# Five low halves of weight splits: the engine that makes them

## The chip, the cores and the metric

One Trainium2 chip, 8 cores, one program on all of them. The metric is the device time in microseconds of the slowest of the 8 cores. The kernel before was timed three times; the median counts.

## The reference, cut to what matters

One layer of a hybrid decoder: 512 prompt tokens (64 of them owned by each core) and 8 sequences of 8 new tokens (one sequence for each core, with 32 pages of cached keys and values behind it). All in float32:

```
h    = rmsnorm(x) * (1 + sc1) + sh1          # sc, sh, ga from silu(c) @ w_ada
q, k, v, z, xbc, dt = split(h @ w_in)
att  = differential attention (prompt: causal; sample: over the pages)
ssd  = Mamba-2 branch of xbc, dt, gated by z
x    = x + ga1 * (concat(att, ssd) @ w_out)
h2   = rmsnorm(x) * (1 + sc2) + sh2
x    = x + ga2 * (relu(h2 @ w_up)**2 @ w_down)
y    = rmsnorm(x) * g_final
```

For this change one thing counts: every product with a weight matrix (w_in, w_out, w_up, w_down) is made from three products of rounded parts. A weight w is split in a high half (w rounded to the format of the fast float32 matmul) and a low half (w minus the high half), the activations likewise, and high x high, high x low and low x high are summed.

## The kernel before, in words

The weights come as a stream of 1 MB blocks of 128 x 2048 (`STREAM`), each of which goes into a place of a ring (five places, one spare, three more late in the kernel). SyncE issues these transfers in order (L417), each as soon as the block that held its place has been used. Blocks of w_ada are used as they come. Each of the others (`WIDE`) is split first: ScalarE writes the high half into one of five buffers (`split_high`, L309, the instruction at L319) and counts up `w_high`; then the low half is written over the block itself by a subtraction of two operands in SBUF (`split_low`, L326, the instruction at L329).

Each engine walks through the same written order of items, `MIDDLE`, then `MIXERS`, then `TAIL`. VectorE makes the low half of a block ahead of the item before the one that uses it, or, in `MIXERS`, at items of its own. Five of the low halves are made by GpSimd instead (`BY_POOL`, L150): those of the first block of x, of the blocks 1 and 2 of w_out, and of the blocks 0 and 1 of w_up. These count up a semaphore of their own, and TensorE waits for one or the other before it uses a block (`parts`, L371).

GpSimd's own queue holds little else: after the low half of the first block of x it issues the gathers of the key and value pages (L448), two groups of four ahead, later ones each when TensorE has used the group whose buffer they take (`pages_used`), and the small loads of the attention bias (L453, L457); behind the last gather stand the four other low halves in a row, and behind these the stores of the states (L465).

The items round the change, in the order of the engines:

- The preparation of h in two halves on VectorE and ScalarE (L1107 and L1108 make the gain `g`, L1119 and L1123 the rounded parts of h), then item `("dt", 0)` on VectorE (four short instructions, L1173 to L1179) and on TensorE (48 matmuls), then `("x", 0)` on TensorE, the first item that needs a split block (L538, L539).
- In `MIXERS`: item `("turn_vs", 0)` (L1254), the low half of w_out's block 0, then `("gate", 0)` on VectorE (L1340 to L1343), `("ssd", 0)` (L1349), `("mix", 1)` (L1138: low half of the turned rows), `("norm", 0)` (L1373 to L1375, then two short instructions on ScalarE), `("mix", 0)` (L1382 four times, and then TensorE turns the rows, L574), the low half of block 3, and `("gain", 0)` (L1359).
- In `TAIL`: items `("out", 0)` to `("out", 3)`. VectorE adds the result of w_out to the rows (`add_rows`, L1391 and L1392, two of each for the blocks 0 and 1, again for 2 and 3), multiplies by a gain (L1408), turns a mean (L1412), and then norms the rows (L1418), after which TensorE turns them and begins with w_up. ScalarE, in the same order, makes the high halves of w_up's block 0 at item `("out", 0)` and of block 1 at `("out", 1)`, each when w_out's block 0 or 1 has been used, since they take the same buffers.

Of the kernel before, what the change touches and what calls it, by code (L numbers as in the profile page):

```python
# [82 lines left out]
    ("tok", 0), ("tok", 1), ("att", 3), ("att_w", 2), ("pv", 4), ("tok", 2), ("tok", 3), ("turn_v", 3), ("tok", 4), ("att_w", 3), ("pv", 5), ("att_v", 0),  # L83
    ("att_t", 2), ("z", 0), ("seg", 0), ("att_v", 1), ("att_t", 3), ("decay", 0), ("pv", 6), ("state", 0), ("turn_vs", 0), ("split", 0), ("split", 1),
    ("att_v", 2), ("y", 0), ("pv", 7), ("att_v", 3), ("gate", 0), ("pv", 8), ("squares", 0), ("pv", 9), ("o", 0), ("ssd", 0), ("mix", 1), ("split", 2),
    ("norm", 0), ("split", 3), ("out_s", 0), ("mix", 0), ("low", 3), ("gain", 0), ("out_s", 1), ("out_s", 2), ("out_s", 3),
# [62 lines left out]
TURNS = [i for i in MIDDLE + MIXERS if i[0].startswith("turn") or i[0] == "pv" and i[1] <= GROUPS]  # L149
BY_POOL = [FIRST[i] for i in (("x", 0), ("out", 1), ("out", 2), ("up", 0), ("up", 1))]  # L150
PROJ = [i for i in MIDDLE if i[0] in ("own", "x", "k", "v", "dt")]
# [19 lines left out]
def program(nc, a, o, scratch):  # L171
    ctx = ExitStack()
    with ctx:
        sems = {}

        def S(name):
            if name not in sems:
                sems[name] = ctx.enter_context(nc.semaphore(name))
            return sems[name]
# [108 lines left out]
        def slot(n):  # L288
            k = PLACE[n]
            return ring[:, k * SLOT:(k + 1) * SLOT] if k < SLOTS else vtk_f[:, :] if k == SPARE else at(more[k - SLOTS], SLOT)  # L290
# [30 lines left out]
        def lowered(n):  # L321

            mine = [i for i in WIDE if (i in BY_POOL) == (n in BY_POOL)]
            return S("w_low_pool" if n in BY_POOL else "w_low"), mine.index(n) + 1

        def split_low(eng, unit, n):  # L326
            s = WIDE.index(n)
            eng.wait_ge(S("w_high"), s + 1)
            unit.tensor_tensor(slot_r(n), slot(n), high_of(s)[0], ALU.subtract).then_inc(lowered(n)[0], 1)  # L329

# [96 lines left out]
        def _(pool):  # L427
# [9 lines left out]
            pool.wait_ge(S("idx_ready"), 1)  # L437

            arrived(pool, FIRST["x", 0])
            split_low(pool, nc.gpsimd, FIRST["x", 0])  # L440
            for g in range(2 * GROUPS):

# [18 lines left out]

            for n in BY_POOL[1:]:
                split_low(pool, nc.gpsimd, n)
            pool.wait_ge(S("state_ready"), 2)
# [584 lines left out]
        def _(v):  # L1049
# [91 lines left out]
            for item in MIDDLE + MIXERS:  # L1141
                kind, n = item
                if item in DENSE:
                    for s in next_slots(item):
                        split_low(v, nc.vector, s)
                if item in TURNS and kind != "pv":
# [23 lines left out]
                elif kind == "dt":  # L1170

                    v.wait_ge(S("sums_ps"), 1)
                    L(v.memset(xp[:, :, 0:3], 0.0))  # L1173
# [170 lines left out]
                elif kind == "ssd":  # L1344
# [7 lines left out]
                    v.memset(small[:, 61:62], 0.0).then_inc(S("mix_ready"), 1)  # L1352
                elif item in (("split", 0), ("low", 3)):
                    split_low(v, nc.vector, FIRST["out", n])
                elif kind == "gain":
# [38 lines left out]
            for item in TAIL:  # L1394
                kind, k = item
                if item != ("out", 3):
                    for s in next_slots(item):
                        if s not in BY_POOL:
                            split_low(v, nc.vector, s)
                if kind == "out" and k % 2 == 1:  # L1400
# [13 lines left out]
                    else:  # L1414
# [7 lines left out]
                        for s in next_slots(item):  # L1422
                            split_low(v, nc.vector, s)
                if item == ("up", 0):
# [127 lines left out]
```

## Time and profile before

| | |
|---|---|
| median of 3 runs | 397.19 us (396.44 to 397.51) |
| the profiled execution | 399.38 us |
| its span, slowest core (core 5) | 397.8 us |
| spans of the other cores | 389.4 to 394.8 us |
| PE busy | 336.3 us (85%) |
| DVE busy | 231.3 us (58%), 335 instructions |
| ACT busy | 176.7 us (44%) |
| POOL busy | 101.6 us (26%), 91 instructions |

A page line such as `L329 DVE TENSOR_TENSOR ring_r<-ring,high_r ... x19 | 47.0, 2481 | 15.8 ...` reads: line 329 of the kernel, VectorE, what it writes and reads, 19 instructions, 47.0 us busy in all, 2481 ns each on the mean, and 15.8 us in which the engine sat idle just before them. PE is TensorE, DVE is VectorE, ACT is ScalarE, POOL is GpSimd, SP is SyncE.

### The profile page before, as it was taken

What the parts mean: (1) busy time and instruction counts of PE and PEld (TensorE: products, weight loads), DVE (VectorE), ACT (ScalarE), POOL (GpSimd) and SP (SyncE); (2) the same over time, 40 slices, a digit from 0 to 9 for tenths busy, and PEclk for the clock granted to TensorE, in tenths of its full rate; (3) what the DMA queues carried; (4) which work ended last, traced back from release to release, by engine and by line L of the source; (5) the groups of instructions that cost most, each with busy time, mean ns of one, the idle gap of its engine ahead of it and who ended that gap; (6) DMA issues with size and microseconds to landing.
All of it is one profiled execution on the core that took longest, in us unless ns stands there. A gap on an engine that the chain in (4) does not pass through costs nothing.

```text
span 397.8 us, 7559 instructions; the slowest of 8 cores (389.4 to 397.8 us)
## 1 busy us (share of the span) xinstructions
PE 336.3 (85%) x2862; PEld 274.1 (69%) x2862; DVE 231.3 (58%) x335; ACT 176.7 (44%) x239; POOL 101.6 (26%) x91
## 2 busy tenths in 40 slices
PE   1866788989995999999999599749539999999993
PEld 0723466867773766679886476439429999999992
DVE  2036564878777243154224413874969877869872
ACT  1413145515467233135522225241346789785741
POOL 1000485004464305350234335340901000000000
PEclk9975789999998799999999857957758999999997
DMA  7999999887989996996437943530914999999900
GB/s 173 315 330 349 310 333 257 310 302 234 331 261 302 316 339 218 320 309 255 143 111 223 257 130 91 179 154 5 367 52 126 358 320 339 343 344 332 405 30 30
DMA packets 18582, 98.49 MB, mean 248 GB/s; under 512 B 3735, under 2 KB 3996, under 8 KB 9076
## 3 DMA queue, kind: packets, MB, share of 16 engines
q1 hardware_dynamic: 12708, 79.98, 60.0%
q0 software_dynamic: 5840, 18.04, 14.7%
q8 instruction: 23, 0.38, 0.4%
q14 instruction: 11, 0.09, 0.1%
HBM read 96.87 MB, written 1.14 MB: 246 GB/s over the span
## 4 chain that ended last, share of the span: by engine, by line
PE 60%; DVE 14%; DMA 11%; issue 7%; ACT 4%; POOL 2%; SPq 1%; DVEq 1%; ACTq 0%; POOLq 0%
PE bank L546 27%; PE bank L538 8%; PE bank L539 8%; DMA ring<-in_weights 5%; PE bank L482 4%; DMA pages<-in_pages_k,idx 3%; DMA pages<-in_pages_v,idx 3%; ACT arena L828 2%; POOL pages L448 2%; DVE ring_r L329 2%; PE bank L656 2%; PE bank L567 2%; DVE arena L1392 2%; PE bank L745 1%; DVE arena L1408 1%
## 5 line engine op out<-in xcount | busy, mean ns | idle before, releaser
L546 PE MATMUL bank<-high_r,arena_r 128*72 128x256 f32 (+1 forms) x352 | 67.3, 293 | 2.6 <-DVE arena_r L1138 2.6
L546 PE MATMUL bank<-ring_r,arena_r 128*72 128x256 f32 (+1 forms) x216 | 62.7, 290 | 0.0
L538 PE MATMUL bank<-arena_r,high_r 128*128 128x260 f32 x224 | 59.7, 288 | 1.8 <-DVE ring_r L329 1.8
L539 PE MATMUL bank<-arena_r,high_r 128*128 128x260 f32 x224 | 58.4, 282 | 0.8 <-issue 0.8
L329 DVE TENSOR_TENSOR ring_r<-ring,high_r 128x2048 fp32r<-128x2048 f32 x19 | 47.0, 2481 | 15.8 <-ACT high_r L319 15.8
L448 POOL DMA_INDIRECT pages<-in_pages_k,idx x32 | 36.9, 1154 | 65.4 <-PE bank L656 58.5
L546 PE MATMUL bank<-pages_r,arena_r 128*72 128x256 f32 x288 | 52.0, 282 | 0.0
L319 ACT ACTIVATE high_r<-ring 128x2048 fp32r<-128x2048 f32 x22 | 41.7, 1905 | 21.7 <-PE bank L546 15.4
L546 PEld LDWEIGHTS bank<-high_r,arena_r 128*72 128x72 f32 (+1 forms) x352 | 48.0, 150 | 4.3 <-issue 4.3
L828 ACT ACTIVATE arena<-bank 128x260 f32<-128x260 f32 (+8 forms) x54 | 23.9, 474 | 58.1 <-PE bank L539 27.0
L538 PEld LDWEIGHTS bank<-arena_r,high_r 128*128 128x128 f32 x224 | 42.2, 188 | 7.8 <-issue 7.7
L448 POOL DMA_INDIRECT pages<-in_pages_v,idx x32 | 32.1, 1003 | 57.2 <-PE bank L567 41.1
L828 ACT ACTIVATE arena<-arena 128x523 f32<-128x523 f32 (+6 forms) x44 | 25.1, 583 | 44.9 <-DVE arena L1392 20.6
L539 PEld LDWEIGHTS bank<-arena_r,high_r 128*128 128x128 f32 x224 | 42.1, 188 | 0.3 <-issue 0.3
L546 PEld LDWEIGHTS bank<-pages_r,arena_r 128*72 128x72 f32 x288 | 37.7, 144 | 0.1
L546 PEld LDWEIGHTS bank<-ring_r,arena_r 128*72 128x72 f32 (+1 forms) x216 | 32.3, 149 | 0.0
L482 PE MATMUL bank<-ring,cT 128*2 128x256 f32 x368 | 29.0, 442 | 1.4 <-DMA ring<-in_weights 1.4
L546 PE MATMUL bank<-arena_r 128*72 128x256 f32 x112 | 29.7, 279 | 0.0
L539 PE MATMUL bank<-arena_r,ring_r 128*128 128x260 f32 x96 | 27.1, 282 | 0.4 <-issue 0.4
L538 PE MATMUL bank<-arena_r,ring_r 128*128 128x260 f32 x96 | 27.1, 282 | 0.0
L329 POOL TENSOR_TENSOR ring_r<-ring,high_r 128x2048 fp32r<-128x2048 f32 x3 | 13.9, 4625 | 46.7 <-ACT high_r L319 46.7
L1092 DVE COPY part<-bank 128x512 f32<-128x512 f32 x12 | 8.3, 688 | 27.7 <-PE bank L488 16.9
(257 smaller groups left out, 572.1 us busy)
## 6 DMA issues: line engine op xcount, KB each, us to landing
ring<-in_weights SPq DMA_DIRECT2D x56, 1024.0 KB
arena<-in_weights SPq DMA_DIRECT2D x12, 1024.0 KB, 10.1
vtk<-in_weights SPq DMA_DIRECT2D x4, 1024.0 KB
arena<-in_x_feat SPq DMA_DIRECT2D x2, 1040.0 KB, 9.4
arena<-in_gains SPq DMA_DIRECT2D x2, 288.0 KB
pages<-in_pages_k,idx POOLq DMA_INDIRECT x32
pages<-in_pages_v,idx POOLq DMA_INDIRECT x32
near<-bias_table POOLq DMA_DIRECT2D x2, 192.0 KB, 7.1
```

The costliest lines, as they stand in the source:

```text
L319: nc.scalar.activation(out, slot(n), ACT.Copy).then_inc(S("w_high"), 1)
L329: unit.tensor_tensor(slot_r(n), slot(n), high_of(s)[0], ALU.subtract).then_inc(lowered(n)[0], 1)
L448: pool.indirect_dma_start(pages[:, g % 2, q * TP:(q + 1) * TP], None, src, bass.IndirectOffsetOnAxis(idx[:, page:page + 1], 0))\
L482: ins = mm(bk[4][r:r + 2, cols], cT[:, 2 * f:2 * f + 2], w[:, f, :], start=(f < 4), stop=(f >= 4 + 2 * biased))
L538: mm(b0[0:m, 0:HF], w_[:, f, c0:c0 + m], x[:, f, 0:HF], start=st, stop=en)
L539: ins = mm(b1[0:m, 0:HF], w_[:, f, c0:c0 + m], x[:, f, HF:T], start=st, stop=en)
L546: ins = mm(out, x_[:, f, m0:m0 + m], w_[:, j, :], start=start and j == 0 and k == 0, stop=stop and j == len(fs) - 1 and k == 2)
L567: ins = mm(bk[6][32 * h:32 * h + 32, 0:VD], pT[0:m, g % 2, q * P + 32 * h:q * P + 32 * h + 32], v_, start=(g == 0 and q == 0), stop=(g == ...
L656: ins = mm(bk[5][32 * h:32 * h + 32, :], qcur[:, h, :], src[:, :, h, :], start=True, stop=True)
L828: return nc.scalar.activation(out, in_, f, **kw)
L1092: v.tensor_copy(part[:, :], bk[4][:, :]).then_inc(S("part_sb"), 1)
L1392: return v.tensor_tensor(xown[0:OWN, cols], xown[0:OWN, cols], mix[0:OWN, cols], ALU.add)
```

## The change

`BY_POOL` goes, and the semaphore `w_low_pool` with it: VectorE makes every low half, in the order of the stream. The low half of x's first block is made at the head of VectorE's item `("dt", 0)`, behind the preparation of h. Those of w_out's blocks 0, 1, 2 are made at items `("low", 0)`, `("low", 1)`, `("low", 2)`, which stand right behind ScalarE's items `("split", 0)`, `("split", 1)`, `("split", 2)`; so block 2's stands ahead of `("norm", 0)`. Those of w_up's blocks 0 and 1 are made at the heads of `("out", 0)` and `("out", 1)`, ahead of `add_rows`. GpSimd waits for the high half of x's first block ahead of its gathers, where it made the low half before.

```diff
-    ... ("turn_vs", 0), ("split", 0), ("split", 1),
-    ("att_v", 2), ... ("ssd", 0), ("mix", 1), ("split", 2),
+    ... ("turn_vs", 0), ("split", 0), ("low", 0), ("split", 1), ("low", 1),
+    ("att_v", 2), ... ("ssd", 0), ("mix", 1), ("split", 2), ("low", 2),
     ("norm", 0), ("split", 3), ("out_s", 0), ("mix", 0), ("low", 3), ("gain", 0), ...
-BY_POOL = [FIRST[i] for i in (("x", 0), ("out", 1), ("out", 2), ("up", 0), ("up", 1))]
...
         def lowered(n):
-            mine = [i for i in WIDE if (i in BY_POOL) == (n in BY_POOL)]
-            return S("w_low_pool" if n in BY_POOL else "w_low"), mine.index(n) + 1
+            return S("w_low"), WIDE.index(n) + 1
...
-            arrived(pool, FIRST["x", 0])
-            split_low(pool, nc.gpsimd, FIRST["x", 0])
+            pool.wait_ge(S("w_high"), 1)
             for g in range(2 * GROUPS):
...
-            for n in BY_POOL[1:]:
-                split_low(pool, nc.gpsimd, n)
             pool.wait_ge(S("state_ready"), 2)
...
                 elif kind == "dt":
+                    split_low(v, FIRST["x", 0])
                     v.wait_ge(S("sums_ps"), 1)
...
-                elif item in (("split", 0), ("low", 3)):
-                    split_low(v, nc.vector, FIRST["out", n])
+                elif kind == "low":
+                    split_low(v, FIRST["out", n])
...
             for item in TAIL:
                 if item != ("out", 3):
                     for s in next_slots(item):
-                        if s not in BY_POOL:
-                            split_low(v, nc.vector, s)
+                        split_low(v, s)
```

## Rows read from the trace of the kernel before

**Rows 1.** The page's fourth part: who holds the chain that ended last.

```profile
PE 60%; DVE 14%; DMA 11%; issue 7%; ACT 4%; POOL 2%; SPq 1%; DVEq 1%; ACTq 0%; POOLq 0%
```

**Rows 2.** The view of one line, L329: ns min/median/max, first and last start.

```profile
L329 DVE TENSOR_TENSOR ring_r<-ring,high_r x19: 2282/2291/5961, 79.0 to 378.3; 128x2048 fp32r<-128x2048 f32 x19
L329 POOL TENSOR_TENSOR ring_r<-ring,high_r x3: 4530/4548/4798, 45.0 to 279.4; 128x2048 fp32r<-128x2048 f32 x3
```

**Rows 3.** POOL's timeline, whole kernel: start, us, engine, line.

```profile
44.98 4.55 POOL L329 TENSOR_TENSOR ring_r<-ring,high_r 128x2048 fp32r<-128x2048 f32 x1 [35.09 <-ACT high_r L319]
49.70 1.03 POOL L448 DMA_INDIRECT pages<-in_pages_k,idx  x1 [0.17 <-issue]
...
247.21 4.53 POOL L329 TENSOR_TENSOR ring_r<-ring,high_r 128x2048 fp32r<-128x2048 f32 x1
263.22 4.53 POOL L329 TENSOR_TENSOR ring_r<-ring,pages_r 128x2048 fp32r<-128x2048 f32 x1 [11.48 <-ACT pages_r L319]
279.36 4.80 POOL L329 TENSOR_TENSOR ring_r<-ring,high_r 128x2048 fp32r<-128x2048 f32 x1 [11.61 <-ACT high_r L319]
284.10 4.70 POOL L329 TENSOR_TENSOR arena_r<-arena,high_r 128x2048 fp32r<-128x2048 f32 x1
```

**Rows 4.** The view of one line, for L1107, L1382 and L1408 on DVE.

```profile
L1107 DVE TENSOR_SCALAR g<-modT x2: 173/1308/2444, 32.7 to 47.1; 128x8 f32<-128x8 f32 x2
...
L1382 DVE SCALAR_TENSOR_TENSOR arena<-qtok,small,rowp x4: 336/338/3089, 264.8 to 268.3; 72x128 f32<-72x128 f32 x4
...
L1408 DVE TENSOR_TENSOR arena<-arena,modbc x2: 687/2743/4799, 284.5 to 291.6; 72x512 f32<-72x512 f32 x2
```

**Rows 5.** DVE's timeline from 40 us to 292 us.

```profile
55.64 0.08 DVE L1173 MEMSET arena<- 128x24 f32 x1
...
247.94 5.96 DVE L329 TENSOR_TENSOR ring_r<-ring,high_r 128x2048 fp32r<-128x2048 f32 x1
253.82 0.68 DVE L1340 TENSOR_TENSOR arena<-bank,toko 72x512 f32<-72x512 f32 x1
...
261.75 0.68 DVE L1373 COPY qtok<-bank 72x512 f32<-72x512 f32 x1
...
279.66 0.41 DVE L1391 TENSOR_TENSOR arena<-bank,modbc 72x256 f32<-72x256 f32 x1
280.18 4.26 DVE L1392 TENSOR_TENSOR arena<-arena 72x256 f32<-72x256 f32 x1
...
289.69 0.42 DVE L1391 TENSOR_TENSOR arena<-bank,modbc 72x256 f32<-72x256 f32 x1
```

**Rows 6.** PE's timeline: the first matmul of x, the last ones of y.

```profile
56.59 0.29 PE L538 MATMUL bank<-arena_r,high_r 128*128 128x260 f32 x1
...
250.17 1.25 PE L758 MATMUL bank<-arena 72*72 72x64 f32 x16
```

**Rows 7.** ACT's timeline: the high halves of w_out 2, w_up 0, w_up 1.

```profile
261.18 1.90 ACT L319 ACTIVATE pages_r<-ring 128x2048 fp32r<-128x2048 f32 x1
...
277.30 1.92 ACT L319 ACTIVATE high_r<-ring 128x2048 fp32r<-128x2048 f32 x1 [7.06 <-PE bank L546]
279.12 1.90 ACT L319 ACTIVATE high_r<-arena 128x2048 fp32r<-128x2048 f32 x1
```

**Rows 8.** DVE's and POOL's timelines at 114 us.

```profile
114.37 2.29 DVE L329 TENSOR_TENSOR ring_r<-ring,high_r 128x2048 fp32r<-128x2048 f32 x1 [0.99 <-ACT high_r L319]
...
114.43 3.06 POOL L448 DMA_INDIRECT pages<-in_pages_k,idx  x1 [0.27 <-issue]
```

**Rows 9.** The list of waits: us in total, times, longest.

```profile
PE bank L656 <- DMA pages<-in_pages_k,idx: 3.8, 1, 3.8
```

**Rows 10.** Cores: span and mean granted clock.

```profile
core 5: 397.8 us, clock 0.895
```

**Rows 11.** One stretch, of core 4, then of core 5: busy us (instructions), granted clock.

```profile
227.00:250.00 23.00, 20.42 (x214) 14.38 (x213) 12.38 (x19) 9.35 (x17) 14.28 (x9) 0.99 0.51 157
...
227.00:250.00 23.00, 23.00 (x144) 16.18 (x136) 6.57 (x10) 7.29 (x10) 10.36 (x9) 0.65 0.40 120
```

More of the change, by code:

```diff
@@ L83 @@
     ("tok", 0), ("tok", 1), ("att", 3), ("att_w", 2), ("pv", 4), ("tok", 2), ("tok", 3), ("turn_v", 3), ("tok", 4), ("att_w", 3), ("pv", 5), ("att_v", 0),
-    ("att_t", 2), ("z", 0), ("seg", 0), ("att_v", 1), ("att_t", 3), ("decay", 0), ("pv", 6), ("state", 0), ("turn_vs", 0), ("split", 0), ("split", 1),
-    ("att_v", 2), ("y", 0), ("pv", 7), ("att_v", 3), ("gate", 0), ("pv", 8), ("squares", 0), ("pv", 9), ("o", 0), ("ssd", 0), ("mix", 1), ("split", 2),
+    ("att_t", 2), ("z", 0), ("seg", 0), ("att_v", 1), ("att_t", 3), ("decay", 0), ("pv", 6), ("state", 0), ("turn_vs", 0), ("split", 0), ("low", 0), ("split", 1), ("low", 1),
+    ("att_v", 2), ("y", 0), ("pv", 7), ("att_v", 3), ("gate", 0), ("pv", 8), ("squares", 0), ("pv", 9), ("o", 0), ("ssd", 0), ("mix", 1), ("split", 2), ("low", 2),
     ("norm", 0), ("split", 3), ("out_s", 0), ("mix", 0), ("low", 3), ("gain", 0), ("out_s", 1), ("out_s", 2), ("out_s", 3),
@@ L321, in lowered, with split_low @@
         def lowered(n):
-            mine = [i for i in WIDE if (i in BY_POOL) == (n in BY_POOL)]
-            return S("w_low_pool" if n in BY_POOL else "w_low"), mine.index(n) + 1
-        def split_low(eng, unit, n):
+            return S("w_low"), WIDE.index(n) + 1
+        def split_low(v, n):
             s = WIDE.index(n)
-            eng.wait_ge(S("w_high"), s + 1)
-            unit.tensor_tensor(slot_r(n), slot(n), high_of(s)[0], ALU.subtract).then_inc(lowered(n)[0], 1)
+            v.wait_ge(S("w_high"), s + 1)
+            nc.vector.tensor_tensor(slot_r(n), slot(n), high_of(s)[0], ALU.subtract).then_inc(S("w_low"), 1)
         def next_slots(item):
@@ L1397, in _ @@
                     for s in next_slots(item):
-                        if s not in BY_POOL:
-                            split_low(v, nc.vector, s)
+                        split_low(v, s)
                 if kind == "out" and k % 2 == 1:
@@ L1422, in _ @@
                         for s in next_slots(item):
-                            split_low(v, nc.vector, s)
+                            split_low(v, s)
                 if item == ("up", 0):
```

## The prediction

> **What bounds the kernel now.** I read the chain of waits first. TensorE holds 60% of it and VectorE 14% [rows 1]; GpSimd, whose work this change takes away, holds next to nothing by name. So the change can't pay through GpSimd's own time. It can pay, or cost, only where VectorE stands in the chain, and the question is what VectorE does there. I went on to the view of line L329, which makes the low halves. On VectorE one takes 2.29 us as a rule and 5.96 us once; on GpSimd it takes 4.5 to 4.8 us [rows 2]. The one long one on VectorE was the clue. It starts at 247.94 and ends at 253.90 [rows 5]; GpSimd's pass over w_out's block 1 lasts from 247.21 to 251.74 [rows 3]. 251.74 and 2.2 make 253.94: VectorE stood still for as long as GpSimd worked, and then needed its usual time.
>
> Then I looked for VectorE instructions far above their own least duration, line by line. There is one for each of GpSimd's five passes, and each ends just after the pass does:
>
> - L1107, 8 columns wide, takes 0.17 us the first time and 2.44 the second, from 47.1 to 49.56 [rows 4]; GpSimd's pass ends at 49.53 [rows 3].
> - L329 takes 5.96, as above.
> - The first of the four L1382 takes 3.09 instead of 0.34, from 264.8 to 267.9 [rows 4]; the pass ends at 267.75 [rows 3].
> - L1392 takes 4.26 and ends at 284.44 [rows 5]; the pass ends at 284.16 [rows 3].
> - L1408 takes 4.80 instead of 0.69 and ends at 289.34 [rows 4]; the next pass ends at 288.80 [rows 3].
>
> L1391 ran at 279.66 inside the fourth pass and took its usual 0.41: one of its operands is a PSUM bank [rows 5]. So an instruction of VectorE that reads and writes SBUF alone waits until GpSimd's pass is over. The Trainium skill (SBUF — State Buffer, "SBUF: two separate sides") states it as an exclusive lock on the port pair that the two engines share, held for a whole instruction, the loser blocked in full. The five rows agree with it.
>
> All five stalled instructions stand on the way to the end. This, and not the 23 us that GpSimd works, is what the change is about.
>
> **The change part by part.** Times are those of core 5, the slowest [rows 10]. A low half on VectorE costs 2.29 us, and the next instruction starts 2.21 after its start, as the ends overlap a little; a turn from one engine to another costs about 0.1.
>
> *A. Block 0 of x.* L1107 loses its stall: 2.44 - 0.17 = 2.27, or some 1.9 if a part of it stays as delay to the next instruction. The preparation of h, at whose end L1173 starts at 55.64 [rows 5], then ends at about 53.4 to 53.8. The low half now stands behind it and lasts until 55.7 to 56.1. TensorE's first matmul of x, which waited for h and dt alone and started at 56.59 [rows 6], now waits for the low half and starts at 55.7 to 56.1: a gain of 0.5 to 0.9, and I take 0.7. The short instructions of dt behind it move back by nothing that counts, as VectorE then waits for x until 64. The gathers start at 45.0 and not at 49.70 [rows 3]. What can spoil this: the new low half falls among gathers. At 114 us a low half and a gather started within 0.1, and the gather took 3.06 while the low half took its 2.29 [rows 8]: here VectorE wins and the gather loses 2.1 at most, less than the 4.7 by which it is early. On the way from 56 to the end TensorE waits for gathers as well, 3.8 us once for keys [rows 9]; each of these is released by TensorE itself, so the wait moves with it. The bounds: nothing arrives (0), or, in a core where GpSimd's pass ended before L1107 could stall, the low half is added and the gain becomes a loss of 2.21 less the 0.95 that TensorE was behind VectorE, +1.3. Below, the whole stall, -2.3.
>
> [...]
>
> *B. Blocks 0 and 1 of w_out.* The stalled low half of block 0 loses 3.7, the one of block 1 is added behind it. Both high halves are ready by then. 247.94 + 2.21 + 2.21 = 252.36, so the gate (L1340) starts at 252.4 and not at 253.82 [rows 5]; what it waits for on TensorE ends at 251.42 [rows 6]. -1.4. (On a core where TensorE is earlier, L1341 stalled instead, and the sum comes out within 0.2 of this.)
>
> *C. Block 2 of w_out.* Here the place is worse than before. VectorE is through with L1138 at 261.8, must wait for the high half until 261.18 + 1.90 = 263.08 [rows 7], and then makes the low half: norm (L1373) starts at 263.16 + 2.21 = 265.37 and not at 261.75 [rows 5], +3.6. Everything to the first L1382 shifts by as much, from 264.8 to 268.4. But the four L1382 then take 1.1 (0.34 for the last, and from start to start 0.26, as the last one started 0.4 behind the end of the first with two between) and not 3.9 (264.8 to 268.3, and 0.34 [rows 4]), -2.8. Together +0.85. ScalarE's high half of block 3 moves by 3.6 too and ends about 0.5 ahead of the turned rows that ScalarE is to round next; low half 3 follows about 0.9 later and is still over 1 us ahead of its use. If that cover is gone it is 0.5 more.
>
> *D. Blocks 0 and 1 of w_up.* At the heads of out 0 and out 1, VectorE now waits for ScalarE. The first high half starts at 277.30 and ends at 279.22, the second at 281.02 [rows 7]. Low halves: 279.3 to 281.5, 281.5 to 283.7. Queued behind them are the adds, and behind these ScalarE's squares, L1408, the norm of the rows and TensorE. The first L1391 started at 278.8 (the row is the second, at 279.66 [rows 5]; ahead of it stand one L1391 and one L1392 of about 0.42 each) and now starts at 283.7: +4.9. From the first L1391 to the start of L1408 is, without a stall, 1.9 (289.69 to 291.6 [rows 4, 5]); L1408 takes 0.69, and L1412 and the next L1391 start 0.35 later. So the second pair of adds starts at 283.7 + 1.9 + 0.7 + 0.35 = 286.65 and not at 289.69 [rows 5]. -3.0. Nothing behind it waits for GpSimd.
>
> The sum: -0.7 - 1.4 + 0.85 - 3.0 = -4.3 us. The profiled execution took 399.38, 1.6 more than its span, and would take 395.1. It lies 2.2 above the median of the three runs; I take the difference from the median: 397.19 - 4.3 = 392.9.
>
> Core 5 is late by one thing more: in the stretch from 227 to 250 TensorE got a clock of 0.65 on core 5, mostly the lower of its two levels, and did 144 matmuls, where core 4 got 0.99 and did 214 [rows 11]. It comes behind a wait for value pages, which this change shifts and doesn't shorten. I leave it as it is.
>
> **The rivals.**
>
> *The early part turns to a loss.* If the low half of x isn't covered by the stall that goes, A is +1.3 and not -0.7, and the time is 394.9. For it speaks that the stall differs with where L1107 falls in the pass; against it the slowest core's full 2.27.
>
> *The clock eats it.* TensorE restarts from gaps at about 269 and 297, and C makes the gap ahead of 269 longer by 0.85. Where the clock stays low, a third of the work of a stretch is lost (144 against 214 [rows 11]); over the 10 us from 269 to 279 that is 3.3, and 1 more behind 297. 392.9 + 4.3 = 397.2, no change. Against it: D shortens the other gap by 3.
>
> *The low stretch goes away.* If shifted timing spares core 5, and every core like it, the low clock at 227, the 70 matmuls that core 5 was behind in 23 us (23 x 70 / 214 = 7.5 us at most, some 7 with what is idle anyway) come back: 397.2 - 4.3 - 7 = 386. Nothing in the change aims at it.
>
> *The stalls aren't GpSimd's.* This is the slower side. If VectorE's long instructions were long for another reason at these places, VectorE would keep them and carry five low halves more: A +1.3, B +2.2, C +3.6, D +4.9, together +12: 409. It decides at one point, L1408: under 1 us or 4.8. Five ends that agree with five passes within 0.55 us, and the L1391 with its PSUM operand, speak against it. The milder form is that VectorE waits longer for ScalarE at out 1; D turns into a loss only if the high halves are over 3.0 later than now.
>
> **How the numbers follow.** Forecast 0.62 (391.4 to 394.4: half a microsecond for each of A, C and D, which don't all go one way, and the spread of the runs, 1.1), early loss 0.15, clock 0.09, low stretch gone 0.07, slower 0.07 between its two forms. The range 390.8 to 395.4 takes the first two with the bounds of A. A measurement here tells 0.3%, about 1.2 us, from no change: faster 0.62 + 0.15 + 0.07 and a little of the clock's case, 0.86; same 0.08; slower 0.06.
>
> **What would show it.** In the changed kernel's profile: no DVE instruction above its kind's usual time (L1107 at 0.17, L1382 at 0.34, L1392 at 0.42, L1408 at 0.69); first matmul of x 0.5 to 0.9 earlier on core 5, a little later where L1107 never stalled; the gate 1.4 earlier against `turn_vs`; 3.6 us more from L1138 to L1373, but only 0.85 more to TensorE's turn; VectorE idle for about 2 us ahead of the two low halves of w_up, and 3.0 less from the end of w_out's block 1 to the second pair of adds. The prediction is wrong if one of these stalls stays, if ScalarE's high halves come later than now, or if the granted clock in the stages behind 262 falls.

## The result, and the profile after

The kernel after takes 391.35 us (median of 4 runs, 390.35 to 392.4), the kernel before, run beside it, 396.81 (4 runs, 396.07 to 397.51). The ratio is 0.9863, with a 95% interval of 0.983 to 0.9896: 5.5 us faster. Forecast were 392.9, or -4.3: the measured time lies in the stated range of 390.8 to 395.4, near its fast end and just outside the 391.4 to 394.4 of its main case.

The profiled execution took 390.35 us. From its page: the span, the line of VectorE's work in the second part, and the fourth part.

```profile
span 388.8 us, 7559 instructions; the slowest of 8 cores (381.6 to 388.8 us)
...
PE 61%; DVE 13%; DMA 11%; issue 7%; ACT 5%; SPq 1%; POOL 1%; DVEq 1%; ACTq 0%; POOLq 0%
...
L327 DVE TENSOR_TENSOR ring_r<-ring,high_r 128x2048 fp32r<-128x2048 f32 x22 | 50.1, 2290 | 22.3 <-ACT high_r L318 22.3
```

The shares of the chain [rows 1] hardly moved: 5 us out of 398 don't show there. VectorE has five low halves more and is busy 225.2 us where it was 231.3, since a stalled instruction counts as busy. All low halves now take 2290 ns on the mean; the 5961 of before [rows 2] is gone.

The view of one line, for three of the lines that were stalled: ns min/median/max, first and last start (lines are numbered some five lower in the kernel after; L1101 was L1107, L1377 was L1382, L1402 was L1408).

```profile
L1101 DVE TENSOR_SCALAR g<-modT x2: 171/172/172, 32.6 to 47.4; 128x8 f32<-128x8 f32 x2
...
L1377 DVE SCALAR_TENSOR_TENSOR arena<-qtok,small,rowp x4: 341/342/348, 261.3 to 262.1; 72x128 f32<-72x128 f32 x4
...
L1402 DVE TENSOR_TENSOR arena<-arena,modbc x2: 689/689/689, 279.6 to 282.6; 72x512 f32<-72x512 f32 x2
```

Beside [rows 4], the longest of each kind fell from 2.44 to 0.17, from 3.09 to 0.35, from 4.80 to 0.69.

One instruction of VectorE was not held by a pass of GpSimd. The timeline of core 5 before:

```profile
263.33 0.68 DVE L1375 TENSOR_REDUCE small<-ztok 72x4 f32<-72x512 f32 x1
```

It reads and writes SBUF alone and starts 0.1 into GpSimd's pass over w_out's block 2 (263.22 to 267.75 [rows 3]), yet it takes the 0.68 that it takes without one; the first L1382, which starts behind it, is held until the pass ends. It is the same on all eight cores of the kernel before.

VectorE's timeline of core 5, the slowest here too: start, us, engine, line.

```profile
53.53 2.29 DVE L327 TENSOR_TENSOR ring_r<-ring,high_r 128x2048 fp32r<-128x2048 f32 x1
55.78 0.08 DVE L1168 MEMSET arena<- 128x24 f32 x1
...
241.94 0.67 DVE L1249 COPY qtok<-bank 8x512 f32<-8x512 f32 x1
242.54 4.47 DVE L327 TENSOR_TENSOR ring_r<-ring,high_r 128x2048 fp32r<-128x2048 f32 x2
246.94 0.67 DVE L1335 TENSOR_TENSOR arena<-bank,toko 72x512 f32<-72x512 f32 x1
...
254.22 0.46 DVE L1132 TENSOR_TENSOR arena_r<-bank,arena_r 128x288 fp32r<-128x288 f32 x1 [1.20 <-ACT arena_r L822]
256.02 2.29 DVE L327 TENSOR_TENSOR ring_r<-ring,pages_r 128x2048 fp32r<-128x2048 f32 x1 [1.34 <-ACT pages_r L318]
258.23 0.68 DVE L1368 COPY qtok<-bank 72x512 f32<-72x512 f32 x1
...
261.29 1.14 DVE L1377 SCALAR_TENSOR_TENSOR arena<-qtok,small,rowp 72x128 f32<-72x128 f32 x4 [0.79 <-ACT small L822]
262.56 0.06 DVE L1380 MEMSET small<- 128x1 f32 x1
...
273.33 2.29 DVE L327 TENSOR_TENSOR ring_r<-ring,high_r 128x2048 fp32r<-128x2048 f32 x1 [5.45 <-ACT high_r L318]
275.54 2.28 DVE L327 TENSOR_TENSOR arena_r<-arena,high_r 128x2048 fp32r<-128x2048 f32 x1
277.75 0.41 DVE L1386 TENSOR_TENSOR arena<-bank,modbc 72x256 f32<-72x256 f32 x1
...
280.68 0.42 DVE L1386 TENSOR_TENSOR arena<-bank,modbc 72x256 f32<-72x256 f32 x1
```

GpSimd's first gather and the last one before its small loads, TensorE's first matmul of x, ScalarE's high half of w_up 0, from the same core's timelines:

```profile
45.29 1.03 POOL L444 DMA_INDIRECT pages<-in_pages_k,idx  x1 [34.72 <-ACT high_r L318]
...
54.02 2.62 POOL L444 DMA_INDIRECT pages<-in_pages_k,idx  x1 [0.27 <-issue]
...
55.97 0.36 PE L532 MATMUL bank<-arena_r,high_r 128*128 128x260 f32 x1 [1.34 <-DVE ring_r L327]
...
271.31 1.92 ACT L318 ACTIVATE high_r<-ring 128x2048 fp32r<-128x2048 f32 x1 [7.33 <-PE bank L540]
```

From these rows and those of before I cut core 5's span into stages, and did the same on every core. The pages come in eight groups of keys and eight of values. The stages end, in this order, at: the first matmul of x; TensorE's first use of the fourth group of keys, of the sixth, and of the fourth group of values; the turned sample values (L1249, before L1254); the gate (L1335); the memset behind the four L1377 ("mix ready"); the second pair of adds; the end.

| stage, us | before, core 5 | after, core 5 | before, mean of 8 | after, mean of 8 |
|---|---|---|---|---|
| to the first matmul of x | 56.59 | 55.97 | 56.36 | 55.54 |
| to the fourth group of keys | 61.30 | 59.90 | 60.34 | 60.02 |
| to the sixth group of keys | 31.54 | 30.28 | 30.55 | 29.20 |
| to the fourth group of values | 66.79 | 66.77 | 66.78 | 66.78 |
| to the turned values | 31.12 | 29.02 | 27.97 | 26.13 |
| to the gate | 6.48 | 5.00 | 5.59 | 5.00 |
| to mix ready | 15.00 | 15.62 | 15.98 | 15.62 |
| to the second pair of adds | 20.87 | 18.12 | 20.76 | 18.11 |
| to the end | 108.1 | 108.1 | | |

On core 5 the four places of the change give -0.62 - 1.48 + 0.62 - 2.75 = -4.23. The span fell by 9.0, from 397.8 to 388.8. The other 4.8 lie between 56 and 242 us, where no instruction was changed. The median of the slowest core fell by 5.5 only: which core is slowest, and by how much, changes from one execution to the next. So two questions went to the chip: whether the stalls are what was said, and what the untouched stretch gained from. In the experiments the few executions of the first chip that were slow on one die are left out, and on the second and third chip, where cores 0 to 3 got a lower clock in nearly all executions of every kernel, that of before too, the means over whole executions are of cores 4 to 7 alone.

### The profile page after: what moved, and what is told of

The parts are those of the page before. It is cut to its first block, busy times and chain, and to the rows that moved or that the text cites. A ratio compares the mean times of both kernels' runs of the same rounds, so it can differ in the third digit from the quotient of the medians.

```text
span 388.8 us, 7559 instructions; the slowest of 8 cores (381.6 to 388.8 us)
## 1 busy us (share of the span) xinstructions
PE 334.7 (86%) x2862; PEld 275.4 (71%) x2862; DVE 225.2 (58%) x340; ACT 176.8 (45%) x239; POOL 81.1 (21%) x86
## 4 chain that ended last, share of the span: by engine, by line
PE 61%; DVE 13%; DMA 11%; issue 7%; ACT 5%; SPq 1%; POOL 1%; DVEq 1%; ACTq 0%; POOLq 0%
PE bank L540 26%; PE bank L532 9%; DMA ring<-in_weights 9%; PE bank L533 8%; PE bank L476 4%; DVE ring_r L327 3%; ACT arena L822 2%; DMA pages<-in_pages_v,idx 2%; PE bank L561 2%; PE bank L650 2%; ACT high_r L318 1%; PE bank L510 1%; PE bank L693 1%; PE bank L739 1%; PE bank L702 1%
## 5 line engine op out<-in xcount | busy, mean ns | idle before, releaser
L532 PE MATMUL bank<-arena_r,high_r 128*128 128x260 f32 x224 | 60.6, 291 | 5.3 <-DVE ring_r L327 5.3
L327 DVE TENSOR_TENSOR ring_r<-ring,high_r 128x2048 fp32r<-128x2048 f32 x22 | 50.1, 2290 | 22.3 <-ACT high_r L318 22.3
L444 POOL DMA_INDIRECT pages<-in_pages_k,idx x32 | 39.6, 1236 | 98.3 <-PE bank L650 56.8
L533 PE MATMUL bank<-arena_r,high_r 128*128 128x260 f32 x224 | 59.3, 286 | 0.0
L532 PEld LDWEIGHTS bank<-arena_r,high_r 128*128 128x128 f32 x224 | 42.9, 191 | 11.0 <-issue 11.0
L444 POOL DMA_INDIRECT pages<-in_pages_v,idx x32 | 32.0, 1001 | 55.5 <-PE bank L561 39.3
L533 PEld LDWEIGHTS bank<-arena_r,high_r 128*128 128x128 f32 x224 | 42.8, 191 | 0.0
L476 PE MATMUL bank<-ring,cT 128*2 128x256 f32 x368 | 27.0, 421 | 1.9 <-DMA ring<-in_weights 1.9
L327 DVE TENSOR_TENSOR ring_r<-ring,pages_r 128x2048 fp32r<-128x2048 f32 x10 | 22.8, 2289 | 5.3 <-ACT pages_r L318 5.3
```

The lines of the kernel that those rows point to most:

```text
L327: nc.vector.tensor_tensor(slot_r(n), slot(n), high_of(s)[0], ALU.subtract).then_inc(S("w_low"), 1)
L444: pool.indirect_dma_start(pages[:, g % 2, q * TP:(q + 1) * TP], None, src, bass.IndirectOffsetOnAxis(idx[:, page:page + 1], 0))\
L476: ins = mm(bk[4][r:r + 2, cols], cT[:, 2 * f:2 * f + 2], w[:, f, :], start=(f < 4), stop=(f >= 4 + 2 * biased))
L532: mm(b0[0:m, 0:HF], w_[:, f, c0:c0 + m], x[:, f, 0:HF], start=st, stop=en)
L533: ins = mm(b1[0:m, 0:HF], w_[:, f, c0:c0 + m], x[:, f, HF:T], start=st, stop=en)
```

## The experiments

They ran in three sets of four kernels, each set on a chip of its own, with the kernel before between them. Means over cores have their standard error. A kernel is compared with the kernel before of its own chip. Times of single stages are from the one profile of each kernel and, where nothing else is said, means of its eight cores.

| kernel | against before (slowest core) | mean over the cores |
|---|---|---|
| before, first chip | 1 | 393.03 ± 0.27 |
| `again` | 0.9801 (0.9748 to 0.9855) | 386.76 ± 0.54 |
| `a_only` | 0.9939 (0.9904 to 0.9974) | 390.94 ± 0.35 |
| `bcd_only` | 0.9869 (0.981 to 0.9927) | 389.57 ± 0.17 |
| `late` | 0.9823 (0.9762 to 0.9884) | 387.30 ± 0.64 |
| before, second chip | | 392.30 ± 0.40 |
| `late2` | | 391.02 ± 0.49 |
| `x0_late` | | 390.01 ± 0.20 |
| `low2_late` | | 384.29 ± 0.65 |
| `adds_first` | | 382.93 ± 0.73 |
| before, third chip | | 391.75 ± 0.49 |
| `again2` | | 386.94 ± 0.19 |
| `adds_first2` | | 383.38 ± 0.34 |

**The change in halves.** `again` is the kernel after; `a_only` moves x's block alone, `bcd_only` the other four alone. Both have this edit, with another list:

```diff
+BY_POOL = [FIRST[i] for i in (("out", 1), ("out", 2), ("up", 0), ("up", 1))]   # bcd_only: (("x", 0),)
...
-        def split_low(v, n):
+        def split_low(v, n, unit=None):
+            if (n in BY_POOL) != (unit is not None):
+                return
```

> The changed kernel once more, as the measure for the three runs beside it on the same chip. Against before: T1 (only the stalls that go and the low halves that come, worked out in the prediction) expects -4.3 us; T2 (something more is won between 56 and 240 us, where the change touches nothing but the start of the page gathers) expects -5 to -6, and a median core that gains more than the slowest. Either way the stages on each core: first matmul of x about -0.8 on the mean, item turn_vs to gate 4.4 longer than a bare copy, L1138 to norm 4.0, w_up's first high half to the second pair of adds 9.4.

> Only part A: x's block 0 is lowered by VectorE and the gathers start at 45; the other four low halves stay on GpSimd. T1: -0.7 against before (first matmul of x 0.6 to 0.9 earlier on the mean of the cores, and no more than that at turn_vs). T2 (the early gathers win more on the way): -1.5 to -2.5, with turn_vs 3 us or more earlier on the mean.

> The four late low halves on VectorE, x's block 0 on GpSimd as before. T1: -1.4 + 0.85 - 3.0 = -3.6 against before, all of it behind turn_vs, nothing ahead of it. T2: the same -3.6, so that the whole change is better than this by 1.5 us or more. If the stalls were not GpSimd's, it would be +11.

Measured on the mean of the cores: -6.3 for all, -2.1 ± 0.4 for x alone, -3.5 ± 0.3 for the other four, and the two add up to -5.6, within their errors of the whole. (Theory 2, T2 in the expectations, had the slowest core gain less than the mean; it gained more, 2.0%.) The four later blocks give what the prediction had for them (-1.4 + 0.85 - 3.0 = -3.55), and in the trace of `bcd_only` all of it lies behind the turned values: 38.85 us from there to the second pair of adds, where before has 42.32. The part of x gives more than its 0.7: the unforeseen gain comes with it.

A part of that is A itself. Core 5 was no good measure of the stall of L1107: on the eight cores before it took between 0.49 and 3.83, 2.69 on the mean, and 2.80 in `bcd_only`. The first matmul of x comes at 56.36 and 57.13 on the mean of the cores in these two profiles, and at 55.15 to 56.08, 55.5 on the mean, in the eleven profiles with x's low half at the head of dt. So A is about 1.2 on the mean of the cores, and not 0.7. Of the 2.1 some 0.9 ± 0.5 is left. (From one profile to the next the same kernel differs by half a microsecond here: 55.54 after, 56.00 in `again`, where 0.8 less than before was expected and 0.4 came.)

**Is it when the gathers start?** With x's block gone from GpSimd its gathers start at 45.3 and not at 49.7 [rows 3]. `late` and `late2` are the kernel after with one wait more, so that the gathers start at 49.6 to 53.4 us again, as before or a little later, while everything else stays.

```diff
             pool.wait_ge(S("w_high"), 1)
+            pool.wait_ge(S("h_low"), 6)
             for g in range(2 * GROUPS):
```

> The changed kernel, but GpSimd also waits until six blocks of the low half of h are made (about 50 us), so that the gathers start where they started before the change, 5 us later than in the changed kernel. T1: the same time as the changed kernel within 0.3 us. T2: 1 to 2 us slower than the changed kernel, with turn_vs later on the mean.

> The same kernel as in the run late, since that one left it open. In the first profiles the stretch from the end of the fourth group of value pages to item turn_vs took over 28.5 us at a low granted clock on 2 of 8 cores of the changed kernel, 1 of 8 and 2 of 8 where the gathers start at 45, and on 4, 4 and 5 of 8 where they start at 50. T1 (that is chance): mean of all core spans as in the changed kernel within 0.7 us, and that stretch long on 1 to 3 cores of 8. T2 (it hangs on the early gathers): 1.5 us more than the changed kernel, and the stretch long on 4 or more.

On the totals the two disagree. `late` is 0.5 above `again` on its chip, less than the errors. `late2` is only 1.3 ± 0.6 under before on its own, where the kernel after is 4.8 under before on the third chip. And on the first chip `late`, whose gathers start as late as those of `bcd_only`, is still 2.3 ± 0.7 faster than `bcd_only`: there x's low half paid as much with late gathers as `a_only` gained with early ones. The traces tell more. GpSimd's and TensorE's timelines of core 7 of `late2`:

```profile
54.33 2.79 POOL L445 DMA_INDIRECT pages<-in_pages_k,idx  x1 [0.27 <-issue]
...
65.40 0.62 PE L477 MATMUL bank<-ring,cT 128*2 128x256 f32 x3 [1.70 <-issue]
67.40 0.41 PE L483 MATMUL bank<-bada,cst 8*2 8x128 f32 x4 [1.38 <-issue]
```

And TensorE's timeline of core 5 before, inside its first x:

```profile
60.79 0.28 PE L539 MATMUL bank<-arena_r,high_r 128*128 128x260 f32 x1 [0.83 <-issue]
...
61.55 0.28 PE L539 MATMUL bank<-arena_r,ring_r 128*128 128x260 f32 x1 [0.35 <-issue]
```

These are gaps in which TensorE waits for nothing that the profile shows; all lie near the end of the last of the eight gathers or up to 3 us behind it (it ends at 64.4 in the first case, at 59.5 in the second). I counted the cores with such a gap of 0.4 us or more behind the first matmul of x and up to 76 us. With gathers that start between 48.3 and 53.4: 3 of 8 before, 2 in `bcd_only`, 4 in `late`, 4 in `late2`, 13 of 32 in all. With gathers that start between 44.0 and 47.9: none of 80, in ten profiles. From the first matmul of x to the fourth group of keys it is 61.46 (`late`) and 62.32 (`late2`) on the mean, 60.02 and 59.95 in the two first profiles of the kernel after. Before it is 60.34, and 61.30 on its slowest core. So the added wait costs 1.4 to 2.4 on the mean in this stage, and the kernel before, whose gathers start earlier than in `late` and `late2`, loses 0.3 there on the mean and 1.4 on its slowest core. What TensorE lacks in the gaps isn't shown.

The second place is the stretch that ends at the turned values, of which the prediction said that nothing in the change aims at it. It has two lengths. In the windows view (busy us and count of PE, PEld, DVE, ACT, POOL; granted clock) of core 1 and core 2 after:

```profile
215.00:240.00 25.00, 22.32 (x142) 15.98 (x142) 6.73 (x13) 7.29 (x10) 7.88 (x9) 0.66 0.41 117
```

```profile
215.00:240.00 25.00, 20.67 (x210) 14.71 (x212) 14.29 (x25) 10.61 (x18) 11.17 (x12) 1.00 0.70 210
```

TensorE has the higher of its two levels (2.4 GHz) all the time in the second, mostly the lower one (1.2 GHz) in the first, as in [rows 11]. A core is through in some 22 to 27.8 us, at clocks of 0.86 and up as a rule, or in 28.5 to 32.4 at 0.68 to 0.78, mostly 0.73. Of the long kind there were:

| gathers start | profiles | cores with the long kind |
|---|---|---|
| about 50 | before, `bcd_only`, `late`, `late2` | 4, 4, 5, 4: 17 of 32 |
| about 45 | after, `again`, `a_only`, `x0_late`, `low2_late`, `adds_first`, `undo_d`, `adds_first2`, `again2`, `probe` | 2, 1, 2, 1, 2, 2, 2, 1, 1, 2: 16 of 80 |

`bcd_only` and `late` differ in who makes x's low half and both have many; `x0_late` and the kernel after differ in when x is ready and both have few. What goes with the count is when the gathers start; `late2` was run to ask just this, and its 4 is what T2 expected. The evidence has a weak place: the profile of `late` is of the slowest of its six executions (390.8 on the mean of its cores, where the table has 387.3), so its 5 may be more than is usual for it. A long stretch costs its core about 5 us, and with eight cores in a run it is the slowest that counts. Why a start 4.4 us earlier, 170 us ahead, changes the odds is not shown by any run, and that it is the cause of the gain is not shown either, since the totals of the first chip speak against it.

**The place of x's low half.**

```diff
                 elif kind == "dt":
-                    split_low(v, FIRST["x", 0])
                     v.wait_ge(S("sums_ps"), 1)
...
+                    split_low(v, FIRST["x", 0])
```

> The changed kernel with the low half of x's block 0 behind the four short instructions of item dt on VectorE and not ahead of them, so that TensorE's first matmul of x comes 2.1 us later while the gathers stay early. If a shift ahead of x is handed on in full and nothing else counts: +2.1 on the changed kernel. If the early gathers are what wins (T2), it is still 1 us or more better than the kernel with x's block on GpSimd (bcd_only), though its first matmul of x is later than there.

The idle time of TensorE ahead of x is 3.66 to 3.81 us on the eight cores, and 0.84 to 1.35 in the kernel after, so x starts 2.3 later against dt. Another 1.5 went lost behind it (61.39 against 59.93 to the fourth group of keys, on cores 4 to 7). TensorE's timeline of core 7:

```profile
58.76 0.36 PE L532 MATMUL bank<-arena_r,high_r 128*128 128x260 f32 x1 [3.66 <-DVE ring_r L327]
...
60.62 0.42 PE L532 MATMUL bank<-arena_r,high_r 128*128 128x260 f32 x1
```

From 59.97 to 63.0 a matmul takes 0.42 where it takes 0.28 in the kernel after: the granted clock between 60 and 63 us is 0.50 here and 1.00 on core 5 after, and in the 8 us behind the first matmul of x it fell on all eight cores here and on none there. By the totals `x0_late` is 2.3 ± 0.4 under before, 2.5 ± 0.7 behind what the kernel after gains on the third chip. `bcd_only` gained 3.5 ± 0.3, so T2's "1 us or more better than `bcd_only`" missed: the early gathers didn't make up for the later x. The head of dt is the right place.

**Is it GpSimd's pass that stalls VectorE?** `undo_d` gives w_up's two blocks alone back to GpSimd (the edit above with another list).

> The kernel after, but the low halves of w_up's blocks 0 and 1 are GpSimd's again (queued behind its last gather, as before); the other three stay with VectorE. Theory 1 (VectorE stands still while GpSimd passes over SBUF): the first adds start some 1 us after the high half of w_up 0 begins, one add and one gain are stalled to over 4 us, and the stage from mix-ready (the memset behind the four L1377) to the second pair of adds is back at about 20.8 us where the kernel after has 18.1: 2.7 to 3.0 us slower than the kernel after, 2.5 to 3.5 us faster than the kernel before. Rival (the stage became shorter for another reason, such as the clock): it stays at 18.1, and the time at that of the kernel after.

The runs scatter too much for a time (400.88 to 417.8 us), but the stage to the second adds went from 18.23 (`again2`) to 21.28 on the mean: +3.05, as expected (+3.01 on cores 4 to 7). VectorE's and then GpSimd's timeline of core 4:

```profile
271.50 4.26 DVE L1398 TENSOR_TENSOR arena<-arena 72x256 f32<-72x256 f32 x1
275.87 4.80 DVE L1413 TENSOR_TENSOR arena<-arena,modbc 72x512 f32<-72x512 f32 x1
...
270.69 4.79 POOL L331 TENSOR_TENSOR ring_r<-ring,high_r 128x2048 fp32r<-128x2048 f32 x1 [30.67 <-ACT high_r L319]
275.45 4.67 POOL L331 TENSOR_TENSOR arena_r<-arena,high_r 128x2048 fp32r<-128x2048 f32 x1
```

The stalled instructions have the very lengths of before (4.26 and 4.80 [rows 4, 5]). The measure that depends least on anything else is the time from the start of w_up's first high half to the second pair of adds. It is 12.39 on each of the eight cores before, 9.37 on each in the kernel after, and 12.39 on each in `undo_d`, all within 0.01.

**Which instructions stall each other.** `probe` adds useless passes of GpSimd in the last 100 us.

```diff
+            for e in range(12):
+                if e % 2 == 0:
+                    pool.wait_ge(S("w_low"), 22 + 2 * e)
+                if e // 2 % 3 == 0:
+                    ins = pool.tensor_tensor(near[:, :, :], near[:, :, :], near[:, :, :], ALU.subtract)
+                elif e // 2 % 3 == 1:
+                    ins = pool.tensor_copy(near[:, :, :], near[:, :, :])
+                else:
+                    ins = pool.memset(near[:, :, :], 0.0)
```

> The kernel after, with twelve short passes of GpSimd added in the last stages, on a buffer that nothing uses any more (128x768 float32 in SBUF): two subtractions of two operands, two copies of one operand, two memsets, and the same six once more, each pair started when the 22nd, 26th, 30th, 34th, 38th, 42nd low half of VectorE ends. The outputs stay right; only the kinds of instruction that VectorE is held up by are asked. Theory 1 (what holds VectorE is the operands in SBUF of both engines, whatever the operation): the low half (2.29 us alone) that starts beside the first of a pair takes longer by what is left of GpSimd's instruction, 1.7 us for a subtraction by its size against the pass of 4.53 us, and VectorE and GpSimd never overlap, for all three kinds. Theory 2 (only GpSimd's two-operand passes hold VectorE): low halves beside the subtractions take 3.5 to 5.7 us, those beside copies and memsets their usual 2.29. In both, the instructions of VectorE that read PSUM (0.41 us) keep their time.

VectorE's timeline of core 5, beside the first subtractions, the first memsets and the second copies (350.48 to 356.07):

```profile
300.03 2.29 DVE L327 TENSOR_TENSOR ring_r<-ring,pages_r 128x2048 fp32r<-128x2048 f32 x1
302.37 1.59 DVE L1442 TENSOR_TENSOR arena_r<-arena,arena_r 128x288 fp32r<-128x288 f32 x1
304.17 3.26 DVE L327 TENSOR_TENSOR ring_r<-ring,pages_r 128x2048 fp32r<-128x2048 f32 x1 [0.21 <-ACT pages_r L318]
...
325.36 2.28 DVE L327 TENSOR_TENSOR ring_r<-ring,pages_r 128x2048 fp32r<-128x2048 f32 x1
...
350.27 5.12 DVE L327 TENSOR_TENSOR ring_r<-ring,pages_r 128x2048 fp32r<-128x2048 f32 x2
355.30 0.41 DVE L1397 TENSOR_TENSOR arena<-bank,modbc 72x256 f32<-72x256 f32 x1
```

And GpSimd's view by line, ns min/median/max of four subtractions, four copies, four memsets:

```profile
L467 POOL TENSOR_TENSOR near<-near x4: 1497/2438/3379, 300.3 to 340.9; 128x768 f32<-128x768 f32 x4
...
L469 POOL COPY near<-near x4: 872/2721/2753, 313.3 to 353.4; 128x768 f32<-128x768 f32 x4
...
L471 POOL MEMSET near<- x4: 740/741/742, 325.6 to 362.1; 128x768 f32 x4
```

The low half that had begun 0.2 ahead of GpSimd keeps its 2.29; it is GpSimd that is held, up to 3.38 for a subtraction that takes 1.50 alone. Then VectorE is held in turn (1.59 for an L1442 that takes 0.45, 3.26 for a low half). So whoever starts second waits, in both directions. The copies, which have one operand, are held alike, up to 2.75 for 0.87, and they hold VectorE: two low halves in a row take 5.12 beside them and 4.49 alone. So theory 2 is out. The memsets take 0.74 all four, the first two inside one low half of 2.28: there theory 1 missed. An add that reads PSUM takes its 0.41 beside a copy, as both theories had it. The Trainium skill (SBUF — State Buffer, "Who interferes with whom") has this rule: a VectorE instruction with two inputs in SBUF contends with a GpSimd instruction that reads SBUF, and not with one that only writes it. The trace agrees for all three kinds: subtractions and copies (1.50 to 3.38, 0.87 to 2.75) contend, memsets (0.74) don't.

**A better order.** The prediction's C said that low half 2 stands in a worse place than before. `low2_late` puts it behind `("mix", 0)`; `adds_first` puts w_up's two low halves behind the first adds as well.

```diff
-    ... ("mix", 1), ("split", 2), ("low", 2),
-    ("norm", 0), ("split", 3), ("out_s", 0), ("mix", 0), ("low", 3), ...
+    ... ("mix", 1), ("split", 2),
+    ("norm", 0), ("split", 3), ("out_s", 0), ("mix", 0), ("low", 2), ("low", 3), ...
...
# adds_first
-                if item != ("out", 3):
+                if item not in (("out", 0), ("out", 1), ("out", 3)):
...
# adds_first, behind the first adds, ahead of the wait for the squares
+                        for e in (("up", 0), ("up", 1)):
+                            split_low(v, FIRST[e])
```

> The low half of w_out's block 2 behind item mix 0, next to block 3's, and not ahead of norm. Norm starts 3.6 us earlier against L1138; block 2 and 3 are then ready at 0.8 to 1.0 us behind the point where TensorE wants them. -2.7 us on the changed kernel (-7 to -8.5 on the kernel before). If TensorE has to wait for each of the two blocks in turn: -1.8.

> As low2_late, and the low halves of w_up's blocks 0 and 1 behind the first adds and L1408's line and not ahead of them. VectorE then starts at 0.5 us ahead of the first high half of w_up: another -0.6, read from the first high half of w_up to the second pair of adds (9.4 us in the changed kernel, 8.8 here). By total time not to be told from low2_late.

> The kernel after with the low half of w_out 2 behind the last L1377 (as in low2_late) and w_up's two low halves behind the first adds (as in adds_first), this time to be measured against the kernel after in the same call. Theory 1: norm comes 3.6 us earlier and the four L1377 aren't stalled, so 3 us of term C come back; behind the first adds w_up's low halves fill time in which VectorE waits: 0.5 more. 3 to 4 us faster than the kernel after, 8 to 10 us faster than the kernel before. Rival (the stage to the second adds is then bounded by low half 2, which TensorE needs): no more than 1 us faster than the kernel after.

> The kernel after once more, beside the two above, so that they are compared on one chip. 5 to 6.5 us faster than the kernel before.

VectorE's timeline of core 5 of `low2_late`:

```profile
251.60 0.46 DVE L1132 TENSOR_TENSOR arena_r<-bank,arena_r 128x288 fp32r<-128x288 f32 x1 [1.20 <-ACT arena_r L822]
251.97 0.68 DVE L1368 COPY qtok<-bank 72x512 f32<-72x512 f32 x1
...
256.30 0.06 DVE L1380 MEMSET small<- 128x1 f32 x1
...
258.20 4.48 DVE L327 TENSOR_TENSOR ring_r<-ring,pages_r 128x2048 fp32r<-128x2048 f32 x2
```

From L1132 to the norm it is 0.37 and not 4.01 as after. Gate to mix ready took 12.11 on the mean of the cores (after: 15.62), and mix ready to the second adds 19.32 (after: 18.11): -2.3 net (-1.7 on cores 4 to 7), where -2.7 was expected. Five cores needed 18.7 to 19.0 for the second of these stages, at a clock of 0.86 to 0.94; the three others needed 19.7 to 20.7 at 0.75 to 0.76. `adds_first2` has 12.01 and 18.62, -3.1 net (-2.6 on cores 4 to 7). As a whole it is 8.4 under before and 3.6 under the kernel after of the same chip, as expected. By the slowest core, on this chip one of cores 0 to 3 in all executions of the three kernels, the medians were 396.07 (392.88 to 401.2), 397.01 (394.84 to 400.6) for the kernel after, and 405.25 for before; so the 3.6 was not measured for the slowest core. What the second edit adds beyond the first can't be told from the totals (1.4 ± 1.0), but in the stage that it aims at it can: from w_up's first high half to the second pair of adds it is 9.37 on each core of `low2_late` and 8.74 on each of `adds_first` and `adds_first2`, where 8.8 was expected.

## Why the prediction was right, and which term was missing

**The stalls.** All five went, at the lengths named. `undo_d` shows for D, and `bcd_only` for B, C and D together, that they, and not GpSimd's 23 us of work, were what the change paid for. The slower rival is out: L1402 takes 0.69. One sentence about them was too wide: "an instruction of VectorE that reads and writes SBUF alone waits until GpSimd's pass is over". L1375 reads one operand in SBUF and doesn't wait (0.68 inside the third pass). L1107 has one such operand too and does; what sets the two apart no run here shows. The sum doesn't use the wider sentence.

**A.** Predicted: low half from 53.4 to 53.8 on, first matmul of x 0.5 to 0.9 earlier. Measured on core 5: 53.53, and 0.62 earlier; 0.82 on the mean of the cores of the two profiles. The early loss didn't come: L1107 was held on all eight cores before, and the one that lost most lost 0.14. The gather under the low half took 2.62 in place of 0.95, a loss of 1.7 where 2.1 was the bound. The size of A was read from one core, whose stall of 2.44 was shorter than the 2.69 of the mean.

**B.** The gate 1.4 earlier against the turned values; 1.48 measured. Where L1341 stalled instead, the gate now comes 0.7 later (5.00 for 4.33) and mix ready 1.4 earlier (15.62 for 17.01), together -0.7; on core 5 B and C make -0.9.

**C.** Norm 3.6 later: from L1132 to the norm 0.37 before, 4.01 after, +3.64. To mix ready +0.85 predicted; from L1132 it is 7.44 before and 8.34 after, +0.90. `low2_late` shows the same 3.6 a second time, by taking it back.

**D.** First adds 6.4 behind the start of w_up's first high half; 6.44 measured. Second pair -3.0 against that start; 12.39 before, 9.37 after, -3.02. The wait for ScalarE ahead of the first low half is 5.45 where I had about 2; it is idle time of VectorE and costs nothing, since the high half itself sets it.

**The clock behind 262.** In the stage from mix ready to the second pair of adds it was 0.80 before and 0.78 after on the mean of the cores, and on core 5 0.75 before and 0.78 after. So the rival "the clock eats it" didn't come.

**The term that was missing** is a gain between 56 and 242 us, of which the prediction had nothing: it said of the waits for gathers that "each of these is released by TensorE itself, so the wait moves with it", and of core 5's low clock "I leave it as it is". The first sentence is true of the wait of 3.8 us that it speaks of [rows 9]. That one comes ahead of the fifth group of keys, whose gathers are released when TensorE has used the third. TensorE's timeline of core 5 before:

```profile
128.84 1.94 PE L656 MATMUL bank<-pages,qcur 128*32 128x512 f32 x8 [3.77 <-DMA pages<-in_pages_k,idx]
```

But the wait doesn't move with TensorE: it is absent on core 5 after, and core 7 had none before. In the list of waits of core 5 after, the one for values is 3.0, where it was 4.0 before:

```profile
PE bank L561 <- DMA pages<-in_pages_v,idx: 3.0, 1, 3.0
```

On the mean of the eight cores TensorE's wait for keys went from 2.5 to 1.6. It isn't the start of the gathers that sets it: it is 2.1 in `again`, the same kernel, and 1.9 in `late` and 1.0 in `late2`, whose gathers start late. What the sentence overlooks is the first eight gathers. They are not released by TensorE but start when GpSimd is free, and that is what A moved by 4.4 us. I had counted the start as an item that must not be late, not as one that could gain.

How much that is worth stays open. The halves put the whole surplus of x's part at -1.4 ± 0.4 (`a_only`'s -2.1 less the 0.7 of the sum), and the larger stalls of L1107 on the other cores take about 0.5 of it. The one profile of the kernel after has -3.5 from 56 to 242 us on the mean of the cores: -0.3 to the fourth group of keys, where late gathers bring gaps, -1.8 in the stretch with two lengths, and -1.3 between the fourth and the sixth group of keys, which is scatter, since `again` has 30.42 there and before 30.55. `late2` speaks for the start of the gathers as the cause of the rest, `late` and `x0_late` by their totals against it. So the time came out faster than the sum by a gain whose cause isn't shown. The rival "the low stretch goes away" was real in a part: not gone, but rarer in the profiles with early gathers.

## What to carry to other kernels

When GpSimd looks free, look at what VectorE does during its passes: search each VectorE line for one instance far above its own least duration, and compare its end with the end of a GpSimd pass. A pass of 4.5 us handed to GpSimd to save VectorE 2.3 cost VectorE up to 4.1 on a short instruction that stands on the path (4.80 for 0.69); moving it back is then a gain, even though VectorE gets more work. Read the size of such a stall on all cores, not on one: L1107 took from 0.49 to 3.83. And when an engine's early work goes away, ask what its queue then starts earlier, and whether the last user of that ever waited.

## What the runs showed of the hardware

- VectorE and GpSimd hold each other up in both directions, whoever starts second: a subtraction of GpSimd 3.38 for 1.50, a copy 2.75 for 0.87, an L1442 of VectorE 1.59 for 0.45. A memset of GpSimd neither holds nor is held (0.74 all four times).
- Which instructions of VectorE a pass of GpSimd of 4.5 us holds differs by their operands and kind: L1392 with two operands in SBUF took 4.26 for 0.42, L1391 with one of two in PSUM its 0.41, and a reduction with its one operand in SBUF (L1375) its 0.68, on all eight cores before.
- A gather issued by GpSimd under a low half takes 2.57 to 2.65 in the kernel after and 2.74 to 2.80 on cores 4 to 7 of `late2`, in place of 0.95.
- TensorE showed gaps of 0.4 to 1.7 us without a visible cause near the end of late gathers or up to 3 us behind it, on 13 of 32 cores, and on none of 80 with early ones.
- An idle time of TensorE of 3.66 us ahead of x was followed by 3 us at a granted clock of 0.50, with matmuls of 0.42 in place of 0.28 (core 7 of `x0_late`); one of 1.34 was not (core 5 after, clock 1.00).
